# First attention: heads outside, query tiles in pairs, V's product from high and low parts with V as the weights

### What does this kernel compute?

```python
def attend_block(args):                       # 128 queries at a time
    qn, qr = args
    s = (jnp.einsum('bqhd,bkhd->bhqk', qn, k_nope, preferred_element_type=jnp.float32)
         + jnp.einsum('bqhr,bkr->bhqk', qr, k_rope, preferred_element_type=jnp.float32))
    p = jax.nn.softmax(s * scale, axis=-1).astype(v.dtype)
    return jnp.einsum('bhqk,bkhd->bqhd', p, v)
```

### Which lines change?

The function `attention` becomes `attention_1`, with the head as the outer loop: a unit is still one head and one query tile, but two neighbouring query tiles of a head form a pair, and keys and values are loaded and split one head at a time, the next head's in the course of the present one. The exponentials are split as they leave the transposes: ScalarE copies the high part out of PSUM, then VectorE subtracts it from the same PSUM tile to get the low part. V is split likewise and is now the stationary operand. For each key tile there are two F32R matmuls: V's high part times the high and low parts of both query tiles (512 columns), and V's low part times the high part (256 columns). The result comes out transposed, so ScalarE copies it, VectorE adds the two halves, and TensorE transposes it back, once per unit. V's products of a pair are spread over the two slots after it. The diff, cut to the order of the work and the new operations:

```diff
...
+        UNITS = H1 * NT
+        PAIRS = UNITS // 2
+        PER_HEAD = NT // 2
+        PW = 2 * P
...
-        PT = k.sb("PT", [P, key_tiles, P])
+        KRH, KRL = k.sb("KRH", [P, SEQ], F32R), k.sb("KRL", [P, SEQ], F32R)
+        KH, KL = ([M["keys_1"][m], k.sb(name, [P, SEQ], F32R)[:]] for m, name in enumerate(("KH", "KL")))
+        VH, VL = ([k.sb(f"{name}{b}", [P, NT, DV], F32R) for b in range(2)] for name in ("VH", "VL"))
+        PT = k.sb("PT", [P, NT, 2, PW], F32R)
+        OT = k.sb("OT", [P, PW])
...
-            between = [[(turn, 0)], [(turn, 1)], [(apply, 0)], [], []][:banks]
-            between[-1] = between[-1] + [(turn, 2), (turn, 3), (apply, 1), (apply, 2)] + [(turn, g) for g in range(4, banks)] + \
...
-                    mm = pe.matmul(pO[:, 0:dv], PT[:, jj, :], values(V, h, jj), start=jj == 0, stop=jj == key_tiles - 1)
...
+            def turn(u, g):
+                pe.wait_ge(S["p_ready"], turned(u, g))
+                if turned(u, g) > 2:
+                    pe.wait_ge(S["moved"], turned(u, g) - 2)
+                for j in range(4):
+                    x = PR[u % 2][:, (4 * g + j) * P:(4 * g + j + 1) * P]
                     tr = pe.transpose(pT[g % 2][:, j * P:(j + 1) * P], x, C["ident"][:])
                 tr.then_inc(S["t_ps"], 1)
 
-            def apply(t, h, g):
-                u = unit(t, h)
-                moved(u, g)
-                if g == 0 and t.first:
-                    for n in range(parts_of_head(h)):
-                        pe.wait_ge(v_loaded[n], 16)
-                if g == 0 and not (t.first and h == 0):
+            def apply(q, g):
+                h = q // PER_HEAD
+                pe.wait_ge(S["moved"], turned(2 * q + 1, g))
+                if g == 0 and q % PER_HEAD == 0:
+                    pe.wait_ge(S["v_split"], LOW_PARTS * (h + 1))
+                if g == 0 and q:
+                    pe.wait_ge(S["o_turned"], q)
+                def rests(j):
+                    return pe.matmul(pO[:, 0:PW], VL[h % 2][:, j, :], PT[:, j, 0, :], start=False, stop=False)
+                for j in range(4 * g, 4 * g + 4):
+                    if j:
+                        rests(j)
+                    mm = pe.matmul(pO[:], VH[h % 2][:, j, :], PT[:, j].rearrange("p a b -> p (a b)"), start=j == 0, stop=j == NT - 1)
+                    if j == 0:
+                        rests(j)
+                if g == GROUPS - 1:
+                    mm.then_inc(S["o_ps"], 1)
...
+            def back(u):
...
+                pe.transpose(pC[:, P:2 * P], OT[:, queries(u)], C["ident"][:]).then_inc(S["o_back"], 1)
...
+            def slot(u):
+                q, second = u // 2, u % 2
+                here, turns, applies = u < UNITS, 1 <= u <= UNITS, 2 <= u < UNITS + 2
+                if here:
+                    scores(u, 0)
+                    scores(u, 1)
+                if turns:
+                    turn(u - 1, 0)
+                    turn(u - 1, 1)
+                if u >= 4 and u % 4 == 1:
+                    modulation(u // 4 - 1)
+                if u >= 4 and u % 4 == 3:
+                    row(u // 4 - 1)
+                if here:
+                    scores(u, 2)
+                    scores(u, 3)
+                if second and applies:
+                    apply(q - 1, 2)
+                    apply(q - 1, 3)
+                if turns:
+                    turn(u - 1, 2)
+                    turn(u - 1, 3)
+                if u >= 4:
+                    back(u - 4)
+                if not second and applies:
+                    apply(q - 1, 0)
+                    apply(q - 1, 1)
+            for u in range(UNITS + 4):
+                slot(u)
...
+            def move(u, g):
+                act.wait_ge(S["t_ps"], turned(u, g))
+                act.activation(PT[:, 4 * g:4 * g + 4, 0, queries(u)], pT[g % 2][:].rearrange("p (a b) -> p a b", b=P), ACT.Copy).then_inc(S["high_moved"], 1)
...
+            def copy_output(q):
+                act.wait_ge(S["o_ps"], q + 1)
+                if q:
+                    act.wait_ge(S["o_back"], 2 * q)
+                act.activation(OT[:], pO[:, 0:PW], ACT.Copy).then_inc(S["o_copied"], 1)
+            def slot(u):
+                if u % 2 == 0 and u >= 4:
+                    copy_output(u // 2 - 2)
+                if 1 <= u <= UNITS:
+                    move(u - 1, 0)
+                    move(u - 1, 1)
+                if u < UNITS:
+                    exp(u, 0)
+                    exp(u, 1)
+                if 1 <= u <= UNITS:
+                    move(u - 1, 2)
+                    move(u - 1, 3)
+                if u < UNITS:
+                    exp(u, 2)
+                    exp(u, 3)
...
+            def move(u, g):
+                high = PT[:, 4 * g:4 * g + 4, 0, queries(u)]
+                dve.wait_ge(S["high_moved"], turned(u, g))
+                dve.tensor_tensor(PT[:, 4 * g:4 * g + 4, 1, queries(u)], pT[g % 2][:].rearrange("p (a b) -> p a b", b=P), high.bitcast(F32),
+                                  ALU.subtract).then_inc(S["moved"], 1)
+            def gather_output(q):
+                dve.wait_ge(S["o_copied"], q + 1)
+                dve.tensor_tensor(OT[:], pO[:, PW:2 * PW], OT[:], ALU.add).then_inc(S["o_turned"], 1)
...
+            def finish(u):
...
+                dve.tensor_scalar(OB[q % 2][:, u % 2, :], pC[:, P:2 * P], inverse[:, u % HELD:u % HELD + 1], None,
+                                  ALU.mult).then_inc(S["o_ready"], 1)
...
+            def slot(u):
+                here, turns = u < UNITS, 1 <= u <= UNITS
+                if here:
+                    maximum(u, 0)
+                if 2 <= u <= UNITS + 1:
+                    move(u - 2, 3)
+                if u % 2 == 0 and 4 <= u:
+                    gather_output(u // 2 - 2)
+                if here:
+                    maximum(u, 1)
+                if turns:
+                    move(u - 1, 0)
+                    move(u - 1, 1)
+                if u % 4 == 1 and u >= 4:
+                    modulation(u // 4 - 1)
+                if u % 4 == 3 and u >= 4:
+                    row(u // 4 - 1)
+                if here:
+                    maximum(u, 2)
+                    maximum(u, 3)
+                    top_of(u)
+                if turns:
+                    move(u - 1, 2)
+                if u >= 4:
+                    finish(u - 4)
+                if turns:
+                    total_of(u - 1)
+                if u % 4 == 3 and u >= 4:
+                    scale_row(u // 4 - 1)
...
+            for u in range(UNITS):
+                slot(u)
+                if u % 2 == 0 and u + 2 < UNITS:
+                    high_queries(u // 2 + 1)
+                if u % 4 == 1:
+                    split(u // 4)
+            for u in range(UNITS, UNITS + 4):
+                slot(u)
...
```

More of the change, by code:

```diff
@@ L1059, with attention_1 @@
 ROW = 256
-def attention(nc, I, C, D, M, stage, copied, heads, dv, key_tiles, scale, nope, key_sets, sets_of_head, value_parts, parts_of_head, load_query,
-              query_dmas, values, out):
+def attention_1(nc, I, C, D, M):
     with ExitStack() as ctx:
[L1077 to L1087, removed]
-        PT = k.sb("PT", [P, key_tiles, P])
[L1089 to L1092, removed]
@@ new lines, in attention_1 @@
+        RQ, QT = k.sb("RQ", [P, 2, PW]), k.sb("QT", [P, 2, PW])
+        QP, QH, QL = ([k.sb(f"{n}{b}", [P, PW], F32R) for b in range(2)] for n in ("QP", "QH", "QL"))
+        PR = [k.sb(f"PR{b}", [P, SEQ]) for b in range(2)]
+        PT = k.sb("PT", [P, NT, 2, PW], F32R)
+        OT = k.sb("OT", [P, PW])
+        OB = [k.sb(f"OB{b}", [P, 2, DV]) for b in range(2)]
+        top, bias, total = ([k.sb(f"{n}{b}", [P, 1]) for b in range(2)] for n in ("top", "bias", "total"))
+        HELD = 8
+        inverse = k.sb("inverse", [P, HELD])
@@ L1093, in attention @@
+        sums, maxima = ([k.sb(f"{n}{b}", [P, GROUPS]) for b in range(2)] for n in ("sums", "maxima"))
+        pS = k.ps("pS", (P, GROUPS, BANK))
         pT = [k.ps(f"pT{b}") for b in range(2)]
@@ L1106, in attention @@
         pC = k.ps("pC")
[L1108 to L1113, removed]
+        pool_keys, dve_keys = slice(0, SEQ * 3 // 8), slice(SEQ * 3 // 8, SEQ)
+        names = """q_loaded q_masked q_high q_low q_split kr_loaded kr_high k_high k_split k_split_dve v_high v_split s_ps maxima_ready top_ready bias_ready
+            p_ready t_ps high_moved moved o_ps o_copied o_turned o_back total_ready inverse_ready o_ready sp_turn copied
             c_loaded tanh_done silu cs_ready ada_loaded ada_multiplied ada_halved ada_summed ada_ps ada_moved gains
@@ L1117, in attention, with turned, highs_ready, queries @@
         S = {n: k.sem(n) for n in names}
[L1118 to L1122, removed]
-        block = ctx.enter_context(nc.Block())
[L1125 to L1144, removed]
+        k_loaded, v_loaded, row_loaded, stored = ([k.sem(f"{n}{b}") for b in range(2)] for n in ("k_loaded", "v_loaded", "row_loaded", "stored"))
```

(276 more changed lines are left out.)

228 lines of the change are left out of this document (104 added, 124 removed).

### Where does the old version spend its time?

How to read it: one execution, slowest core, us unless ns; L and a number is a source line. 1 busy time by engine, 2 the same in 40 slices (tenths; PEclk the granted TensorE clock), 3 DMA queues, 4 the chain that set the end, 5 groups by cost and what they waited for, 6 DMA issues and landing times. The chain is left out here.

```text
span 4366.0 us, 61138 instructions
## 1 busy us (share of the span) xinstructions
PE 4022.8 (92%) x21445; PEld 3412.4 (78%) x21445; DVE 2973.9 (68%) x3831; ACT 2433.6 (56%) x3867; POOL 1231.3 (28%) x846
## 2 busy tenths in 40 slices
PE   8989799999897997999799999997698799999995
PEld 8978689888776876888678888886687588888872
DVE  6667555555486884444477777774655799999985
ACT  6733333333323554333388888887422577777773
POOL 0000145445300110000288888884000111111114
PEclk9999899999998998999899999998899799999998
DMA  6666733333496433222440000004543688888987
GB/s 230 219 212 235 230 113 110 104 118 111 145 287 195 138 105 124 67 67 67 106 163 15 15 23 15 15 10 150 195 155 111 227 319 318 316 321 326 377 318 303
DMA packets 417337, 728.63 MB, mean 167 GB/s; under 512 B 121744, under 2 KB 314384, under 8 KB 396304
## 3 DMA queue, kind: packets, MB, share of 16 engines
q1 hardware_dynamic: 382560, 642.02, 43.0%
q10 hardware_dynamic: 20640, 50.87, 3.3%
q0 software_dynamic: 13968, 33.58, 2.0%
HBM read 601.84 MB, written 213.91 MB: 187 GB/s over the span
## 5 line engine op out<-in xcount | busy, mean ns | idle before, releaser
L2675 POOL TENSOR_TENSOR a_PL<-a_PT,a_PH 128x512 fp32r<-128x512 f32 x512 | 674.4, 1332 | 133.5 <-ACT a_PH L2794 130.3
L2844 DVE TENSOR_REDUCE a_part<-a_pA 128x1 f32<-128x1024 f32 (+1 forms) x384 | 360.0, 955 | 95.4 <-PE a_pA L2698 90.9
L2792 ACT ACTIVATE a_PT<-a_pB 128x512 f32<-128x512 f32 x576 | 340.7, 592 | 78.6 <-PE a_pB L2721 77.3
L2794 ACT ACTIVATE a_PH<-a_PT 128x512 fp32r<-128x512 f32 x576 | 364.4, 633 | 18.4
L3478 POOL DMA_INDIRECT w_XG<-between_h,all_slots x65 | 120.8, 1858 | 779.0 <-PE e_pT L3760 724.8
L1397 ACT ACTIVATE a_PT<-a_pT 128x512 f32<-128x512 f32 x128 | 69.5, 594 | 409.0 <-PE a_pT L1327 409.0
L1432 DVE TENSOR_REDUCE a_maxima<-a_pS 128x1 f32<-128x512 f32 x256 | 176.0, 689 | 132.6 <-PE a_pS L1309 131.1
L1341 PE MATMUL a_pO<-a_V,a_PT 128*128 128x128 f32 x2048 | 249.4, 275 | 1.0 <-DVE a_PT L1445 1.0
L1341 PEld LDWEIGHTS a_pO<-a_V,a_PT 128*128 128x128 f32 x2048 | 243.4, 192 | 6.5 <-DVE a_PT L1445 1.2
L1239 POOL TENSOR_TENSOR a_QL<-a_RQ,a_QT 128x512 fp32r<-128x512 f32 x16 | 20.5, 1284 | 800.6 <-DVE a_QP L1467 800.6
L2739 PE MATMUL a_pO<-a_PL,a_VH 128*128 128x512 f32 x576 | 225.7, 392 | 3.1 <-DVE a_PL L2854 2.1
(11 more groups left out here) (651 smaller groups left out, 10617.5 us busy)
## 6 DMA issues: line engine op xcount, KB each, us to landing
w_gate<-in_moe_w_gate SPq DMA_DIRECT2D x47, 2048.0 KB, 7.7
w_up<-in_moe_w_up SPq DMA_DIRECT2D x47, 2048.0 KB, 12.4
w_down<-in_moe_w_down SPq DMA_DIRECT2D x46, 2048.0 KB
between_yb<-e_Y ACTq DMA_DIRECT2D x46, 512.0 KB, 7.0
a_row_w<-in_w_ada SPq DMA_DIRECT2D x16, 1024.0 KB, 5.5
between_x<-m_X SPq DMA_DIRECT2D x32, 512.0 KB, 2.8
between_yb<-a_zeros SPq DMA_DIRECT2D x32, 512.0 KB, 14.6
between_tv<-pz_OV SPq DMA_DIRECT2D x16, 576.0 KB, 2.9
```

The lines of the kernel that those rows point to most:

```text
L2675: pool.tensor_tensor(PL[:, t % RING, :], PT[:, t % RING, :], PH[:, t % RING, :].bitcast(F32), ALU.subtract).then_inc(S["p_low"], 1)
L2792: act.activation(PT[:, t % RING, :], pB[t % 2][:], ACT.Exp, scale=scale).then_inc(S["p_ready"], 1)
L2794: act.activation(PH[:, t % RING, :], PT[:, t % RING, :], ACT.Copy).then_inc(S["p_high"], 1)
L2844: dve.tensor_reduce(part[:, h, r % (NG2 // G4):r % (NG2 // G4) + 1], src, AX_X, ALU.max).then_inc(S["maxed"], 1)
```

### What were the times without the change?

| what | value |
|---|---|
| time, median of 3 | 4360.51 us (4360.27 to 4362.08) |
| profiled execution, own time | 4367.83 us |
| profiled execution, span in the trace | 4366.0 us |
| busy over the span: TensorE, VectorE, ScalarE, GpSimd | 92%, 68%, 56%, 28% |
| first and last start of a score product of the first attention | 513.3 us, 1165.5 us |
| granted TensorE clock, 560 to 1166 us | 1.00 |

### What was predicted before the run?

TensorE bounded the first attention before; with the change, the loop through VectorE and ScalarE would eat its gain. About +10 us for 32 pairs, +6 for tail and splits, -6 for the start gave 4370 us, range 4322 to 4396.

### What happened to the run time?

New time over old: 1.0042, so close to no change.

| | before | after |
|---|---|---|
| time, median | 4361.3 us (4360.27 to 4366.94, 4 runs) | 4381.1 us (4375.21 to 4382.93, 4 runs) |
| ratio to before, 95% interval | | 1.0042 (1.003 to 1.0054) |
| profiled execution, own time (span) | 4367.83 us (4366.0) | 4382.93 us (4381.0) |
| first to last start of a score product of the stage | 513.3 to 1165.5: 652.2 us | 511.7 to 1172.8: 661.1 us |
| first product of the next stage | 1187.8 us | 1197.4 us |

The kernel became slower by 0.42%. Of the 15.0 us between the two profiled spans, 9.6 are there when the next stage's first product starts. Scores take 8.9 us longer from first to last, the end after the last score 2.3 longer, and the first score comes 1.6 earlier. The other 5.4 us come in later stages, which the change does not touch. Runs of the kernel before alone lie between 4356.83 and 4374.45 us, so no cause is given to these 5.4.

What follows compares the result with a forecast made beforehand.

Steps and rivals of the forecast that it cites:

- TensorE alone gains: First attention, on TensorE alone: V's product falls from 3.7 to 2.9 us a unit, the unit from 10.1 to about 9.4.
- The loop through VectorE and ScalarE sets the pace: First attention: the moves through ScalarE and in-order VectorE, followed over two units, take 20.7 us a pair against 20.2.
- VectorE's low part, output, sums and extras: One term of the two-unit loop, on VectorE after the second half's move: 2.3 us.
- The gain is eaten by the two banks of transposes: First attention: longer moves through two transpose banks use up TensorE's saving, leaving 20.7 us a pair against 20.2.
- Pace, start and end: 32 pairs add about 10 us; the longer tail and later heads' splits on ScalarE add 6; the shorter start takes 6 off.
- The other side: Queues shift until TensorE still sets the pace; 64 units save 0.7 us each, about 4316 us; faster was given 0.33.

### Why was the prediction right?

The main cause of the outcome: TensorE's work did get shorter, but it waits 40.4 us of the 560 us from 560 to 1120 us (none before) each time for the low part of a unit's last group of transposed exponentials. VectorE makes that low part only after the extra work of the slot (one unit's turn in the queue: output, sums, query or weight split, gate row) and the next slot's first maximum. With the same work in another order, the extras placed where VectorE waits for ScalarE after the bias, the waits fall to 8.4 us and the kernel takes 4330.85 us: some 50 us less than with the change, and 0.73% less than without it.

**TensorE alone gains: right.** The prediction took V's product from 3.7 to 2.9 us a unit and the unit from 10.1 to 9.4 us. Measured distances of 0.23 and 0.12 us make 2.8 us for V's product. With the extras moved, a unit of the steady stretch takes 9.75 us (10.17 before) while TensorE still waits 8.4 us in 560, so without waits about 9.6, as an estimate: 0.6 us saved for the 0.7 forecast.

**The loop through VectorE and ScalarE sets the pace: right in kind, near in size by luck.** The prediction followed the queue over two units and wrote 20.7 us a pair against 20.2 before; its terms as listed add up to 21.05. In the steady stretch a pair took 21.08 us, against 20.35 before. But the sum used unstretched times, and with GpSimd's large operations cut to 4 columns each a pair took 20.23 us. So the unstretched loop was over-sized by 0.5 us (0.8 as listed), and the stretching of VectorE's instructions beside GpSimd, 0.85 us a pair, was not in it at all. The loop alone eats the gain; the stretching makes it a loss. Most of the stretching falls into the term "VectorE's low part, output, sums and extras" of every second unit, put at 2.3 us. From the start of that low part to the next maximum it took 2.58 us on average and 2.02 with GpSimd quiet; in the longest stall it took 4.63, as the weight split's subtraction ran 2.73 us instead of 0.69.

**"The gain is eaten by the two banks of transposes": the place is right, the cause is named too widely.** The waits do stand at the transposes that need a bank, and the prediction had the delayed last low part that frees it. But with the same two banks and the last low part of a unit made right behind the third, the kernel takes 4341.05 us. The banks are enough to be faster than before; the order in VectorE's queue is what holds one of them too long. Nor is VectorE's load by itself the limit: cutting the subtraction to one column of 128 leaves 20.9 us of waits, more than moving the extras does.

**Pace, start and end: the stage's sum is right because its errors cancel.** The prediction added 10 us for the pace, took 6 off for a shorter start and added 6 for the end and the later heads' splits: +10 in all. Up to the next stage's first product 9.6 us were measured. The pace cost 17.5 us over the 24 pairs of the steady stretch. The first score came 1.6 us earlier and the first eight units took 8.7 us less. From the last score to the next stage's first product it took 24.6 us instead of 22.3. What the later heads' splits on ScalarE cost was not separated. The rest of the 20 us lies in later stages and in the spread between runs, and has no shown cause.

**The other side.** The time if TensorE set the pace was put at 4316 us; 4330.85 us with the extras moved, 11.3 us of the waits for low parts still in the whole stage, shows that this side was near, one reordering away.

### What carries over to other kernels?

When a cheaper product is bought with longer moves by other engines, follow the queue of each of those engines through one period and ask what stands in front of the instruction that frees TensorE's next bank. Busy shares do not show it: VectorE here waited 160 us for ScalarE in the same stage in which TensorE waited 47 us for VectorE. Look for a gap in which the engine waits anyway, here right behind the bias that starts ScalarE's exponentials, and put the work that nobody waits for there instead of between two instructions that hand back buffers; here that took 50 us off. Instructions that another engine stretches are the first to move: in the gap the weight split's subtraction took 2.62 us on average and the stage was still the shortest of all.

### What was not expected of the hardware?

Some of VectorE's instructions that read and write SBUF alone were stretched while GpSimd ran. The weight split's 128x512 subtraction went from 0.69 to as much as 2.78 us, and its 128x512 copy to F32R from 0.43 to as much as 2.45 us, both with the split moved into the gap behind the bias. Those that read one operand from PSUM were not: the 128x512 subtractions that make the low parts took 0.69 us at most in all 256 cases of the kernel after, and the 128x256 sum with a row from PSUM 0.43 us. In the longest stall of the kernel after, the weight split's subtraction ended at 826.35 us. That is 0.6 us after GpSimd's sum of 1024 elements, begun at 823.38, should have ended (about 825.75, by its mean of 2.39 us), as if the subtraction had started only then.

The Trainium skill, page "SBUF — State Buffer", section "SBUF: two separate sides", says that VectorE and GpSimd share a port pair as an exclusive lock, taken by VectorE in a two-port mode or, against a GpSimd instruction that reads SBUF, with two SBUF inputs, and that the loser waits for the whole instruction. The traces agree: the subtraction with both inputs in SBUF took 2.73 us instead of 0.69 beside a GpSimd sum on SBUF, and 0.69 in every case with GpSimd's large operations cut to 4 columns.

A long wait also costs TensorE's clock. The windows around the longest stall, in which TensorE waits 3.44 us until 827.70 (the column after the busy times is the granted clock):

```profile
820.00:824.00 4.00, 4.00 (x26) 3.43 (x24) 2.29 (x6) 3.00 (x9) 3.92 (x2) 1.00 0.00 0
824.00:827.70 3.70, 0.26 (x4) 0.05 (x2) 3.70 (x4) 0.60 (x1) 3.54 (x3) 0.98 0.92 306
827.70:830.70 3.00, 3.00 (x9) 2.53 (x10) 2.07 (x4) 0.60 (x1) 0.58 (x1) 0.50 0.20 82
```

In the 3 us after it the granted clock was 0.50, the 1.2 GHz level, and score products started 0.43 us apart instead of 0.23, so such a stall costs more than its own length. Moving the extras into the gap took 35.9 us of waits for low parts out of the stage (47.2 to 11.3), and 43.9 us off the time from its first to its last score; how much of the rest is clock was not separated.
